# Value products over both groups' 128 columns, one PSUM bank for each group

## The edit

Each value product now loads the values of both groups, 128 columns, and writes 128 partitions of its own group's bank (bank 6 for group 0, bank 7 for group 1); the half that belongs to the other group isn't read. Both mixers use these two banks, B first: the first value product of mixer A in each group waits until y of mixer B has read both banks. y is two operations on 64 partitions each instead of one on 128. A chunk now begins at mixer A's first block, so that the chunks of mixer A hold other blocks than before (still 33 chunks). Two sorts of waits on TensorE that other waits imply are left out.

```diff
--- before.py
+++ after.py
@@ -495,7 +495,7 @@
         blocks = [(n, b) for n, job in enumerate(jobs) for b in range(-(-job_width(job) // P))]
         chunks = []
         for block in blocks:
-            if not chunks or len(chunks[-1]) == 4 or block[0] >= chunks[-1][0][0] + 2:
+            if not chunks or len(chunks[-1]) == 4 or block[0] >= chunks[-1][0][0] + 2 or block == (FIRST_A, 0):
                 chunks.append([])
             chunks[-1].append(block)
         last_chunk = {b[0]: k for k, c in enumerate(chunks) for b in c}
@@ -541,13 +541,14 @@
             b = "csw".index(br)
             return eng.tensor_scalar(probs, probs, rsum[:, n:n + 1], gateT[:, r, g, b:b + 1], ALU.mult, ALU.mult)
 
-        def sum_bank(m):
-            return ps[:, 7 - m, :]
+        def sum_bank(g):
+            return ps[:, 6 + g, :]
 
         att_turns = [e for e in events if e[0] in ("t", "out_b")]
         y_done = {e: n + 1 for n, e in enumerate(e for e in events if e[0] == "y")}
 
-        last_pv = {m: max(last_chunk[n] for n in range(N_JOBS) if mixer[n] == m) + 1 for m in range(2)}
+        last_pv = {(m, g): max(last_chunk[n] for n in range(N_JOBS) if (mixer[n], jobs[n][2]) == (m, g)) + 1
+                   for m in range(2) for g in range(NG)}
 
         def att_bank(e):
             return ps[:, 4 + att_turns.index(e) % 2, :]
@@ -561,6 +562,11 @@
                     prob_ready(pe, n)
                 else:
                     pe.wait_ge(s_addb, n + 1)
+
+        def copied_for_bank(k):
+
+            at = att_turns.index(("t", k)) + 2
+            return at < len(att_turns) and events.index(att_turns[at]) < events.index(("pv", k))
 
         def h_tile(t, part):
 
@@ -1182,13 +1188,16 @@
                 elif what == "y":
 
                     done = y_done[what, n]
-                    dve.wait_ge(s_pv, last_pv[n])
                     if done > 1:
                         dve.wait_ge(s_yhi, done - 1)
                         dve.wait_ge(s_ylo, done - 1)
-                    nc.vector.tensor_tensor(y_full.rearrange("p h (r j) -> p h r j", r=NR),
-                                            sum_bank(n).rearrange("p (r h j) -> p h r j", r=NR, h=HG),
-                                            zT[:, n, :, :].rearrange("p h (r j) -> p h r j", r=NR), ALU.mult).then_inc(s_yf, 1)
+                    for g in range(NG):
+                        dve.wait_ge(s_pv, last_pv[n, g])
+                        heads = slice(g * HD, (g + 1) * HD)
+                        last = nc.vector.tensor_tensor(y_full[heads].rearrange("p h (r j) -> p h r j", r=NR),
+                                                       sum_bank(g)[heads].rearrange("p (r h j) -> p h r j", r=NR, h=HG),
+                                                       zT[heads, n, :, :].rearrange("p h (r j) -> p h r j", r=NR), ALU.mult)
+                    last.then_inc(s_yf, 1)
                 elif what == "y_low":
                     dve.wait_ge(s_yhi, y_done["y", n])
                     nc.vector.tensor_tensor(yT[:, n, 1, :, :].bitcast(F32R), y_full, yT[:, n, 0, :, :],
@@ -1429,7 +1438,7 @@
                     if n == 0:
                         pe.wait_ge(s_ta, all_read)
                         pe.wait_ge(s_td, dve_turns(len(turns)))
-                    for job in sorted({job for job, _ in chunks[n]}):
+                    for job in sorted({job for job, b in chunks[n] if b == 0}):
                         job_scaled(pe, job)
                     att_free(pe, (what, n))
                     for q, (job, b) in enumerate(chunks[n]):
@@ -1438,14 +1447,17 @@
                                          soft[job % N_SOFT][:, b * P:b * P + keys], eye)
                     last.then_inc(s_t, 1)
                 elif what == "pv":
-                    prob_ready(pe, n)
+                    if not copied_for_bank(n):
+                        prob_ready(pe, n)
                     for q, (job, b) in enumerate(chunks[n]):
                         br, r, g = jobs[job]
+                        if b == 0 and opens[job] and br == "a":
+                            pe.wait_ge(s_yf, y_done["y", 1])
                         nb = -(-job_width(jobs[job]) // P)
                         keys = N_C if br == "c" else P
-                        v = vc[:, g, :] if br == "c" else \
-                            {"a": va, "s": vs, "w": vw}[br][:, first_key(jobs[job]) // P + b, g * HD:(g + 1) * HD]
-                        last = mm(sum_bank(mixer[job])[g * HD:(g + 1) * HD, r * P:(r + 1) * P], v,
+                        v = vc[:, :, :].rearrange("p g d -> p (g d)") if br == "c" else \
+                            {"a": va, "s": vs, "w": vw}[br][:, first_key(jobs[job]) // P + b, :]
+                        last = mm(sum_bank(g)[:, r * P:(r + 1) * P], v,
                                   probT[0:keys, n % N_PT, q * P:(q + 1) * P], start=(b == 0 and opens[job]),
                                   stop=(b == nb - 1 and closes[job]), skip_group_check=True)
                     last.then_inc(s_pv, 1)
```

## The computation

```python
h = rms_norm(x, norm_g);  proj = h @ w_in            # split into q, k, v, z of both mixers
# mixer A (8 heads, 2 groups of keys and values, 64 wide): top-256 tokens by an indexer
o_a = einsum('bqgrk,bqkgd->bqgrd', masked_softmax(q_a . k_a + bias), v_a)
# mixer B (8 heads, 2 groups): compressed, selected and window branches, each with a gate
o = gate_c * (p_c @ v_c) + gate_s * (p_s @ v_s) + gate_w * (p_w @ v_w)
y = concat([o_a * silu(z_a), o_b * silu(z_b)])
x = x + y @ w_out
```

## The kernel as it stood

| what | before |
|---|---|
| median of 3 runs | 272.79 us (272.42 to 274.89) |
| the profiled execution | 272.16 us, span 270.4 us on its slowest core |
| busy: PE, PEld, DVE, ACT, POOL | 92%, 80%, 72%, 58%, 53% |
| the chain that ended last: PE, DVE, ACT, POOL, DMA | 56%, 22%, 8%, 6%, 4% of the span |
| value products (L1448) in that chain | 8% of the span |
| transposes (L1437), logits (L1422), output (L1393) in it | 5%, 6%, 5% |
| PE busy, 205 to 255 us | 50.0 of 50 us |

### Its profile

How to read it: one execution, slowest core, us unless ns; L and a number is a source line. 1 busy time by engine, 2 the same in 40 slices (tenths; PEclk the granted TensorE clock), 3 DMA queues, 4 the chain that set the end, 5 groups by cost and what they waited for, 6 DMA issues and landing times.

```text
span 270.4 us, 5094 instructions; the slowest of 8 cores (268.4 to 270.4 us)
## 1 busy us (share of the span) xinstructions
PE 248.3 (92%) x1796; PEld 217.2 (80%) x1796; DVE 195.5 (72%) x392; ACT 156.8 (58%) x489; POOL 143.4 (53%) x168
## 2 busy tenths in 40 slices
PE   8578999998999999988999999976978999999975
PEld 3377998985878999978989999966857776768865
DVE  0459779423789999968999999997994777662431
ACT  4446986264274478539998653868763746461210
POOL 2294364919994024756531784811899894952000
PEclk9979999999999999999999999997997999999979
DMA  6999125450004540461433607996000006000002
GB/s 163 312 328 321 56 78 169 153 161 0 1 2 155 155 159 0 138 175 33 146 136 93 219 13 168 215 289 231 0 1 2 0 2 233 1 2 0 4 0 78
DMA packets 16555, 29.70 MB, mean 110 GB/s; under 512 B 1169, under 2 KB 13329, under 8 KB 15506
## 3 DMA queue, kind: packets, MB, share of 16 engines
q1 hardware_dynamic: 16528, 29.38, 35.9%
q10 hardware_dynamic: 2, 0.00, 0.0%
HBM read 28.86 MB, written 0.52 MB: 109 GB/s over the span
## 4 chain that ended last, share of the span: by engine, by line
PE 56%; DVE 22%; ACT 8%; POOL 6%; DMA 4%; issue 2%; SPq 0%; POOLq 0%; ACTq 0%
PE ps L1274 15%; PE ps L1448 8%; PE ps L1270 8%; DVE selmask L1049 8%; PE ps L1422 6%; PE ps L1437 5%; PE ps L1393 5%; DMA w_raw<-in_w_narrow 4%; PE ps L1314 2%; ACT w_high L775 2%; PE ps L1233 2%; DVE x_in L995 2%; POOL w_low L696 2%; POOL ssq L664 1%; DVE w_low L1007 1%
## 5 line engine op out<-in xcount | busy, mean ns | idle before, releaser
L696 POOL TENSOR_TENSOR w_low<-w_raw,w_high 128x512 fp32r<-128x512 f32 (+1 forms) x36 | 50.8, 1411 | 12.6 <-DVE w_high L1000 9.5
L1274 PE MATMUL ps<-w_high,ht_parts 128*128 128x256 f32 (+1 forms) x384 | 51.5, 288 | 0.0
L1274 PEld LDWEIGHTS ps<-w_high,ht_parts 128*128 128x128 f32 x384 | 47.9, 196 | 0.1
L1049 DVE TENSOR_SCALAR_CACHE_REDUCE selmask<-score,topk_state 128x1024 bf16<-128x1024 f32 x33 | 44.0, 1334 | 0.9
L663 POOL TENSOR_SCALAR ssq<-ssq 128x1 f32<-128x1 f32 (+2 forms) x24 | 10.5, 439 | 42.7 <-ACT va L796 32.6
L762 ACT ACTIVATE junk<-ps 128x64 bf16<-128x64 f32 (+2 forms) x74 | 16.9, 245 | 23.5 <-PE ps L1274 22.7
L1274 PE MATMUL ps<-w_low,ht_parts 128*128 128x256 f32 (+1 forms) x192 | 26.5, 281 | 1.1 <-POOL w_low L696 1.1
L1274 PEld LDWEIGHTS ps<-w_low,ht_parts 128*128 128x128 f32 x192 | 24.3, 192 | 1.2 <-POOL w_low L696 1.2
L973 ACT ACTIVATE attention<-ps 128x512 f32<-128x512 f32 (+2 forms) x29 | 15.7, 564 | 14.0 <-PE ps L1437 13.9
L664 POOL TENSOR_TENSOR ssq<-ssq,minus_half 128x1 f32<-128x1 f32 (+2 forms) x24 | 20.6, 859 | 2.5
L1274 PE MATMUL ps<-w_high,hq_parts 128*128 128x256 f32 (+1 forms) x160 | 21.6, 288 | 0.0
(11 more groups left out here) (191 smaller groups left out, 564.6 us busy)
## 6 DMA issues: line engine op xcount, KB each, us to landing
w_raw<-in_w_chunks SPq DMA_DIRECT2D x16, 1024.0 KB, 5.9
x_in<-in_x SPq DMA_DIRECT2D x8, 512.0 KB, 13.3
attention<-in_lines SPq DMA_DIRECT2D x8, 256.0 KB, 7.0
w<-in_w_cmp SPq DMA_DIRECT2D x1, 1024.0 KB, 5.0
wo_raw<-in_w_chunks SPq DMA_DIRECT2D x1, 1024.0 KB, 5.6
w_raw<-in_w_narrow SPq DMA_DIRECT2D x1, 896.0 KB, 9.5
attention<-in_lines SPq DMA_DIRECT2D x4, 192.0 KB, 6.8
x_in<-in_xq SPq DMA_DIRECT2D x1, 512.0 KB, 10.9
```

The source lines that it names most:

```text
L696: nc.gpsimd.tensor_tensor(lo.bitcast(F32R), raw, hi, ALU.subtract).then_inc(s_wlo_pool, 1)
L1049: link(nc.vector.tensor_scalar(selmask[:, :], score, at, start, op, ALU.add, accum_out=into))
L1274: last = mm(bank[:, 0:w.shape[1]], h.bitcast(F32R), w, start=begin, stop=end)
```

## A guess before measuring

It took TensorE to bound the chain from 204 us to the end: -6.2, +3.4, about +1.0 and +0.7 us sum to -1.1 us. With half of -1.2 us from before 204 us, it predicted 271.1 us, between 268.4 and 273.8.

## On the chip

The kernel now needs 0.57% more time.

| what | before | changed |
|---|---|---|
| median of 20 runs | 272.69 us (271.73 to 274.89) | 274.43 us (273.34 to 276.13) |
| the profiled execution | 272.16 us, span 270.4 us | 274.05 us, span 272.3 us |
| ratio to before | | 1.0057, 95% interval 1.0041 to 1.0073 |

The changed kernel is slower by 0.57%, 1.6 us. The forecast was 271.1 us.

A forecast was written before the change was run, and what follows sets the result against it.

The forecast's parts named there:

- A switch between 64-column products and full-width work costs about 0.15 us each way, and with 128 columns it goes.: Value products after 204 us: 48 ways in or out of 24 stretches, about 41 removed, -6.2 us.
- Two groups in one chunk overlap, which ends.: Chunks with two blocks of each group save 0.42 us by overlap; losing it in eight chunks after 204 us, +3.4 us.
- The wide products keep the pace of 0.107 us a record.: Value products on TensorE: 128-column loads were taken to run at 0.107 us a record, at no extra cost.
- 6.2 less 3.4: After 204 us: 6.2 us gained from removed switches, less 3.4 us lost with the overlap of the two groups.
- TensorE stands 1.0 us before mixer A's first product.: Wait for y of mixer B: VectorE ends at about 241.7 us, TensorE began that product at 240.75; about 1.0 us.
- The second y operation at the end adds 0.7 us in the open.: End of the kernel: y as two operations instead of one adds 0.7 us.
- Before 204 us the change brings 0.6 us.: Before 204 us: the same trade is worth -1.2 us on TensorE, which waits for other engines there; half taken.
- The implied waits are worth nothing.: TensorE's left-out waits: worth nothing by themselves, since full-width transposes that follow waits show no gap.
- The strongest way to the slower side: Float32 loads of 128 columns at 0.124 us each instead of 0.107, over some 200 records: +3.4 us, about 274.5 us.

## Looking back

### Why the prediction was wrong

The changed kernel is slower by 0.57% (0.41 to 0.73%), about 1.6 us, because what the wide value products need besides takes more than they bring. The wide loads bring 3.1 us: with 64-column products put back into the changed kernel it took 277.75 us against 274.43 (1.69% and 0.57% more than the kernel before, timed beside each). But both mixers must then share two PSUM banks. TensorE waits 1.5 us until y of mixer B has read them; without that wait alone the kernel took 272.42 us, 0.25% less than before. And y becomes two operations of 0.69 us, with a fall of TensorE's clock behind the last one on many cores; with one operation at the end alone it took 273.26 us, 0.11% more than before. Either of the two removed brings the kernel back to the time of before or under it. A forecast of about 1.6 us faster met 1.7 us slower at the median.

- *A switch between 64-column products and full-width work costs about 0.15 us each way, and with 128 columns it goes.* Right. The idle time of 0.17 us in front of the weight loads vanished, the transposes behind a value product fell from 0.59 to 0.44 us, and both came back with 64 columns. The Trainium skill, TensorEngine Tiling (Array Packing), Key Properties, says that changing the tiling mode drains TensorE; the trace agrees, with idle time at each change that costs 0.15 us.
- *Two groups in one chunk overlap, which ends.* Right. Such chunks went from 0.60 to 0.89 us. Moving only the blocks of mixer A, so that fewer chunks held both groups, cost 1.5 us in the kernel before (274.78 us against 273.23 beside it), where 1.7 was expected for it. The same section of the Trainium skill says that different tiles can load weights and multiply in parallel; the trace agrees: eight records take the time of four (0.43 us and one switch).
- *The wide products keep the pace of 0.107 us a record.* Slightly off, and this is one of the mis-sized terms. A chunk of eight takes 0.89 us, 0.111 a record; over the some 190 records after 204 us that is 0.8 us. The stages say the same: without the wait below, the products and transposes after the first product of branch w were 2.0 us shorter than before, where the forecast had 6.2 less 3.4, that is 2.8.
- *TensorE stands 1.0 us before mixer A's first product.* Mis-sized: it stood 1.5 us. The estimate put TensorE's arrival where it was before, at 240.75 us of the span, and y's end at 241.7. But the same change brings it there earlier. Counted from the last weight load of the logits ahead (239.18 us before, 238.78 now, on the slowest cores), TensorE's loads were done after 1.34 us before and after 1.03 us now, because the chunk ahead holds only two blocks and its switches are gone; the 240.75 us also held 0.2 us of a switch that goes. VectorE, whose y stands behind the softmax of those logits, began it after 1.12 us in both kernels. Without the wait the stretch of mixer A's products took 18.7 us instead of 20.3, and the time fell by 2.2 us, give or take 0.7.
- *The second y operation at the end adds 0.7 us in the open.* Right for the operation, but it missed what the longer wait does to TensorE's clock. This is the step that was missing altogether: TensorE stood idle 2.33 us instead of 1.53, and on four of eight cores instead of one the last output products ran for a while at a granted clock of 0.5, 1.4 us longer. With matmuls nobody needs in that gap no core showed it, and the time was 273.86 us, 0.2% less, which is within the two intervals. One operation instead of two saved 1.2 us, 0.7 of it the operation itself.
- *Before 204 us the change brings 0.6 us.* It brought nothing that shows: from the first logits to the first product of branch w the cores took 19.7 us before and 19.55 after at the median. TensorE waits for other engines there in both kernels, on core 4 twice for VectorE (1.8 and 1.2 us).
- *The implied waits are worth nothing.* The rows bear it out (0.89 and 0.44 us with and without them). With them put back the kernel took 275.49 us; the interval overlaps that of the changed kernel, but is too wide to exclude a cost of 1 us by the time alone.

The four mis-sized terms, 0.8 for the pace, 0.5 or more for the wait, up to 1.4 on the slowest core for the clock and 0.6 for the early part, make 3.3 us at most. The forecast was off by 3.3 us at the median. How much of the clock's share falls on the slowest core varies from run to run, so this agreement is partly luck. With the gap filled the kernel still took 0.36% (1.0 us, give or take 0.6) more than before, where the stages give 0.2 or 0.3, and with one y operation at the end 0.11% more, where they give 0.4 us less. What makes up those 0.7 us is open. The strongest way to the slower side that was named, wide loads at 0.124 us a record, did not happen; the waits at the two places where y is read did.

### What to carry to other kernels

When a change makes one engine faster up to a point where it must wait for another, size the wait with the new arrival time, not the old one: what it gains right ahead of the join is lost first. An array shape that is faster by itself may need other buffers; count the new waits and the extra evacuations that sharing them brings, and those at the very end of the kernel count in full. A kernel that keeps the wide products and reads the sums without holding up TensorE was not tried.

### What the runs showed of the hardware

- Two value products of 64 columns each in different column halves of TensorE ran wholly side by side, float32 included: eight records in 0.60 us with the waiting of one switch in it, 1.02 us when all were in one half.
- An elementwise operation on 64 partitions took VectorE as long as on 128: 688 ns against 682 for 512 columns.
- Small differences of idle time changed how often TensorE's granted clock fell before the last output products: on 1 core of 24 after 1.5 or 1.6 us, on 17 of 32 after 2.3 us, on none of 8 when the gap was filled. A core that lost it took 8.9 to 9.0 us for the last stage instead of 7.5.
